# mLSTM scores of a tile: one computation for both scan directions, placed among the output-gate projections

**Profiler page.** How to read it: one execution, slowest core, us unless ns; L and a number is a source line. 1 busy time by engine, 2 the same in 40 slices (tenths; PEclk the granted TensorE clock), 3 DMA queues, 4 the chain that set the end, 5 groups by cost and what they waited for, 6 DMA issues and landing times.

```text
span 1228.1 us, 9884 instructions
## 1 busy us (share of the span) xinstructions
PE 1054.3 (86%) x3389; PEld 539.5 (44%) x3390; DVE 364.4 (30%) x614; ACT 231.4 (19%) x415; POOL 57.4 (5%) x93
## 2 busy tenths in 40 slices
PE   4698699999899999999885997459999999999960
PEld 1132245554345454845674454424444444444420
DVE  3925532222620420240355564501101101101107
ACT  3604011111100110111243132101111111111112
POOL 4000000000000000000001000010000000000012
PEclk9998899999999999798886998569999999999985
DMA  8913330332200101001203203628899999899425
GB/s 289 412 53 137 137 132 31 137 137 98 107 1 2 69 3 69 18 4 65 77 11 94 112 35 131 246 83 318 313 326 319 314 324 320 313 326 319 175 71 202
DMA packets 69745, 194.32 MB, mean 158 GB/s; under 512 B 3336, under 2 KB 4016, under 8 KB 66449
## 3 DMA queue, kind: packets, MB, share of 16 engines
q1 hardware_dynamic: 57210, 149.81, 34.4%
q0 software_dynamic: 8608, 30.39, 6.8%
q10 hardware_dynamic: 3896, 13.70, 2.8%
HBM read 174.98 MB, written 18.91 MB: 158 GB/s over the span
## 4 chain that ended last, share of the span: by engine, by line
PE 75%; DVE 13%; ACT 6%; issue 2%; DMA 1%; POOL 0%; SPq 0%; POOLq 0%; DVEq 0%; ACTq 0%
PE banks L1336 11%; PE banks L1652 9%; PE banks L1630 9%; PE banks L1635 9%; PE banks L1463 6%; PE banks L1311 5%; PE banks L1374 4%; PE banks L1558 4%; PE banks L1337 3%; PE banks L1611 1%; PE banks L1394 1%; PE banks L1261 1%; PE banks L1395 1%; PE banks L1435 1%; PE banks L1423 1%
## 5 line engine op out<-in xcount | busy, mean ns | idle before, releaser
L1336 PE MATMUL banks<-arena 128*128 128x512 f32 x320 | 164.2, 595 | 2.4 <-ACT arena L577 1.0
L1652 PE MATMUL banks<-arena 128*128 128x512 f32 x256 | 113.7, 597 | 11.3 <-ACT arena L759 11.3
L1630 PE MATMUL banks<-arena 128*128 128x512 f32 x256 | 115.6, 605 | 1.1 <-DVE arena L1185 1.1
L1635 PE MATMUL banks<-arena 128*128 128x512 f32 x256 | 112.5, 592 | 0.0
L1337 PEld LDWEIGHTS banks<-arena 128*128 128x128 f32 x320 | 60.8, 190 | 76.5 <-issue 76.5
L1311 PE MATMUL banks<-arena 128*128 128x512 f32 x128 | 59.8, 626 | 21.7 <-DVE arena L831 21.7
L1630 PEld LDWEIGHTS banks<-arena 128*128 128x128 f32 x256 | 49.6, 194 | 64.1 <-issue 64.1
L1652 PEld LDWEIGHTS banks<-arena 128*128 128x128 f32 x256 | 47.3, 190 | 68.2 <-issue 68.2
L1635 PEld LDWEIGHTS banks<-arena 128*128 128x128 f32 x256 | 48.6, 190 | 61.2 <-issue 61.2
L1197 DVE TENSOR_TENSOR arena<-banks,arena 128x512 f32<-128x512 f32 x16 | 11.1, 692 | 211.6 <-PE banks L1635 211.6
L1558 PE MATMUL banks<-arena 128*128 128x512 f32 x160 | 71.6, 606 | 1.7 <-DVE arena L1061 1.7
(11 more groups left out here) (344 smaller groups left out, 1090.2 us busy)
## 6 DMA issues: line engine op xcount, KB each, us to landing
arena<-in_w_gate SPq DMA_DIRECT2D x16, 2048.0 KB, 8.9
arena<-in_w_up SPq DMA_DIRECT2D x16, 2048.0 KB, 10.5
arena<-in_w_down SPq DMA_DIRECT2D x16, 2048.0 KB, 10.0
arena<-in_w_ada SPq DMA_DIRECT2D x12, 2048.0 KB, 10.1
arena<-in_w_in SPq DMA_DIRECT2D x7, 2048.0 KB, 10.0
expert_output<-arena ACTq DMA_DIRECT2D x16, 512.0 KB, 8.1
expert_output<-arena POOLq DMA_DIRECT2D x1, 4608.0 KB, 39.3
arena<-in_w_out SPq DMA_DIRECT2D x2, 2048.0 KB, 7.7
```

Of the source, the lines that this page charges most:

```text
L1336: M(ps[:, b, :], lhs, hT[:, k, CTX:TOK], start=k == 0, stop=k == KD - 1)
L1630: mm = M(ps[:, 2, :], xT[:, k, :], wg[:, k, :], start=k == 0, stop=k == KD - 1)
L1635: mm = M(ps[:, 3, :], xT[:, k, :], wu[:, k, :], start=k == 0, stop=k == KD - 1)
L1652: mm = M(ps[:, 5 + c, :], aT[:, k, :], wd[:, k, c * CH:(c + 1) * CH], start=k == 0, stop=k == FF // P - 1)
```

**Old kernel.**

| what | value |
|---|---|
| time, median of 3 runs | 1225.91 us (1224.93 to 1225.95) |
| profiled execution, its own time | 1229.99 us |
| its span | 1228.1 us |
| TensorE matmul busy | 1054.3 us, 86% |
| VectorE busy | 364.4 us, 30% |
| ScalarE busy | 231.4 us, 19% |
| chain that ended last, by engine | PE 75%, DVE 13%, ACT 6% |

**Task.**

```python
logd = jnp.where(lower, b[..., :, None] - b[..., None, :] + ig[..., None, :], -jnp.inf)
m = jnp.maximum(inter, jnp.max(logd, axis=-1))
s = jnp.einsum('bhjd,bhsd->bhjs', q, k) * jnp.exp(logd - m[..., None])
num = sc_inter[..., None] * jnp.einsum('bhjd,bhde->bhje', q, m_mat0) + jnp.einsum('bhjs,bhse->bhje', s, v)
...
m_mat = decay[..., None, None] * m_mat0 + jnp.einsum('bhs,bhsd,bhse->bhde', w, k, v)
...
h_f, (cf, nf, mf) = mlstm_scan(qh, kh, vh, g[:, 0], jax.nn.log_sigmoid(g[:, 1]), ...)
h_b, (cb, nb, mb) = mlstm_scan(rev(qh), rev(kh), rev(vh), rev(g[:, 2]), rev(jax.nn.log_sigmoid(g[:, 3])), ...)
```

**Patch.** The scores of a tile are computed right after that tile's output-gate group, in PSUM bank 0, copied by ScalarE to a new SBUF tile `qk_all` (over gate rows that are no longer read), and read from there in both directions. The score matmuls within the scan are gone, as is the multiplication's wait for them; before the first broadcast TensorE waits for the last copy, since both use bank 0.

```diff
+    qk_all = area(W0, NT, H, P)
...
+        act.wait_ge(S["m_ready"], 1)
         for n in range(NT, 2 * NT):
             values_gates(n)
+            t = n - NT
+            act.wait_ge(S["s_done"], t + 1)
+            link(A(qk_all[:, t], ps[:, 0, :].rearrange("p (h j) -> p h j", h=H), ACT.Copy), "s_read")
...
             dve.wait_ge(S["w_ready"], i + 1)
-            dve.wait_ge(S["s_done"], i + 1)
+            if i == 0:
+                dve.wait_ge(S["s_read"], NT)
...
-            link(TT(pbuf[:, i % 2], wbuf[:, i % 2], ps[:, 1, :].rearrange("p (h j) -> p h j", h=H), ALU.mult), "p_ready")
+            link(TT(pbuf[:, i % 2], wbuf[:, i % 2], qk_all[:, t], ALU.mult), "p_ready")
...
+        def scores(t):
+            if t:
+                pe.wait_ge(S["s_read"], t)
+            for h in range(H):
+                mm = M(ps[:, 0, h * P:(h + 1) * P], kT[:, h, t * P:(t + 1) * P], qT[:, h, t * P:(t + 1) * P],
+                       start=True, stop=True)
+            mm.then_inc(S["s_done"], 1)
...
         for n in range(NT, 2 * NT):
             token_group(n)
+            scores(n - NT)
...
-        def scores(i):
-            d, t = steps[i]
-            if i:
-                pe.wait_ge(S["p_ready"], i)
-            for h in range(H):
-                mm = M(ps[:, 1, h * P:(h + 1) * P], kT[:, h, t * P:(t + 1) * P], qT[:, h, t * P:(t + 1) * P],
-                       start=True, stop=True)
-            mm.then_inc(S["s_done"], 1)
-
+        pe.wait_ge(S["s_read"], NT)
         broadcast_m(0)
-        scores(0)
...
             mm.then_inc(S["intra_done"], 1)
-            if i + 1 < NSTEP:
-                scores(i + 1)
```

More of the change, by code:

```diff
@@ L282, in emit @@
         qrow_ready qc_done qc_read dec_done vo_done vo_read vones
-        bc_done e_ready w_ready s_done p_ready kw_ready inter_done inter_read intra_done num_ready upd_done st_ready
+        bc_done e_ready w_ready s_done s_read p_ready kw_ready inter_done inter_read intra_done num_ready upd_done st_ready
         mstate_t h_ready hsq hss hrs yml_ready yt_done yt_read wo_done wo_sq wo_ss wo_rs x2_sq x2_ss x2_rs h2_ready h2t_done h2t_read
```

**Outcome.** The edit hardly moved the run time (+0.37%).

The changed kernel takes 1230.12 us (median, 1228.35 to 1231.48) against 1225.93 us: ratio 1.0037, 95% interval 1.0024 to 1.005, that is 4.2 us more (2.9 to 6.1). The prediction said 1227.4 us and "within 0.2%" as the likeliest case. The same kernel in a later comparison, on another occasion: ratio 1.0024 (1.0014 to 1.0035), 2.9 us more. It is slower by about 3 to 4 us.

A forecast was written before the change was run, and what follows sets the result against it. TensorE was taken to set the pace in the output-gate projections, mostly VectorE and ScalarE in the scan. Adding 4.5 us and returning 3.3 gave +1.2, with second-step tenths about +1.5 us: 1227.4 us, range 1225.0 to 1230.0.

The forecast's parts named there:

- within 0.2%: Whole kernel: its time stays within 0.2% of the kernel before, given a chance of 0.65.
- took back 3.3 us: Scan: removing score groups from its chain returns 3.3 us, from the first, second and eighth steps.
- The price of the addition: Output-gate projections, where TensorE sets the pace: five added score groups at 0.89 us each add 4.5 us.
- "What comes back" in the first two steps: Scan's first two steps: score groups leaving the chain return 1.71 us in the first and 0.89 us in the second.
- the strongest way to a slower kernel: Scan's second step: emptier TensorE stays at slower clock, intra and update cost some 1.8 us more, 1229.2 us; slower overall 0.29.
- The 0.67 us of the eighth step: Scan's eighth step: state update starts 6.35 us after the multiplication instead of 5.68; removing the group returns 0.67 us at most.
- The middle steps: Scan's middle steps: 5.68 us from multiplication to state update, TensorE working beside; removing groups or reading SBUF returns nothing.

**Why the prediction was wrong.**

It said 1.5 us slower, and so no change that counts; the kernel is 3 to 4 us slower. The main cause: five score groups were put into a stretch in which TensorE works without a break, where they cost their full 4.52 us, and the ten taken out of the scan return almost nothing. With the ten removed and no group added anywhere, the scores being left out of the computation, the kernel took 1225.87 us against 1225.08, a ratio of 1.0 (0.9991 to 1.0009), where the prediction took back 3.3 us.

- **The price of the addition was right.** Five groups of 0.89 us were put at 4.5 us; two profiles of the changed kernel show 47.91 us instead of 43.39 from a mark ahead of the output-gate groups to the first broadcast. With every group computed twice, and the scan's code as before, the stage grew by 8.97 us and the total by 8.1 us (6.3 to 10.1); the scan took 67.73 us there instead of 69.23 and 68.51, which leaves 7.5 to 8.2 us of the stage and the scan together. With the groups computed once and the scan's code as before, the total rose by 7.2 us (5.6 to 8.9), more than the stage shows; that excess was located only in part (0.9 to 1.3 us in the profile of the first output projection), and it did not grow with the number of groups.
- **"What comes back" in the first two steps was the step that failed.** It counted 1.71 us for the first and 0.89 us for the second, the lengths of the score groups on the chain. From the first to the third multiplication by the scores, 11.61 and 11.62 us passed in two profiles before, and 10.62 and 10.64 after: 1.0 us instead of 2.6, and with the removal alone 10.99, 0.6 us. Even that is an upper reading: with ten groups in the scan and the added ones ahead of it, 11.34 and 10.84 us passed. The score groups of both steps did leave the chain. What took its place is the clock: the second step's `intra` went from 1.16 to 2.02 us, the broadcast ahead of it runs 2.00 us, and it now stands on the chain. In the kernel before, TensorE ran `intra`, scores, update and a broadcast in a row after its idle stretch and was at 2.4 GHz for the second step; with the scores gone it had done only `intra`, update and a broadcast by then, at 1.2 GHz throughout, and the clock rose during the second update. The lengths of the neighbours were taken as fixed while their engine lost work. The prediction named this course as the strongest way to a slower kernel, with 1229.2 us, but its sum put nothing for it.
- **What shows that it is the clock.** The second step's `intra` took 1.16 us in all four profiles of kernels with score groups in the scan, and 2.02 us in all three without them and with nothing in their place. With three matmuls whose result nobody reads put ahead of the first step of the changed kernel, the clock was up by the first `intra` (0.89 us), and the first two steps took 8.78 us instead of 10.62, the scan 65.89 instead of 67.76. In the total this could not be resolved (ratio 1.0028, 1.0016 to 1.004, against 1.0037 and 1.0024 without them). The Trainium skill, page "TensorE: Matmul & The Clock Gate", Part 1, puts it as "the default state is throttled, and activity releases the throttle"; the trace agrees, with a granted clock of 0.71 in the scan's 65 us where the fuller TensorE had 0.82 and, in a second profile, 0.87. What exactly delays the rise, the missing groups themselves or the moment at which the steps now start, these runs do not separate.
- **The 0.67 us of the eighth step were no property of that step.** The prediction took them back because the state update waited for TensorE there. In a second profile of the kernel before, that step took 7.20 us instead of 7.89, with no wait for TensorE. The new kernel has 7.20 us in both its profiles, so the term is 0.67 us or nothing, depending on the execution. And the last step lost 0.23 us (8.82 us against 8.59 from the ninth multiplication to the last numerators), with `inter` there at 1.2 GHz (2.06 us against 1.47).
- **The middle steps were right.** Their 5.68 us from multiplication to state update are VectorE's and ScalarE's; they are 5.67 us after, and reading the scores from SBUF changed nothing (0.69 us for the multiplication in both).

Sum by stages: +4.52 us in the projections; in the scan -1.47 us against one profile of the kernel before (69.23 to 67.76) and -0.75 us against the other (68.51); net +3.1 to +3.8 us, and measured were 4.2 (2.9 to 6.1) and 2.9 us (1.7 to 4.3). The error of the prediction lies in the 3.3 us that it took back, of which the traces show 0.75 to 1.47.

**What to carry to other kernels.**

Saving half of an engine's work is worth little where another engine sets the pace, and moving the other half to where this engine sets the pace costs it in full; compare the two places, not the two amounts. Matmuls that fill TensorE between dependent steps can pay back part of their cost by the clock (three useless ones more shortened the scan from 67.76 to 65.89 us in the profile, though the total did not resolve it): when they go, price the groups that stay at the lower clock as well. A wait that stands in only one step of many alike deserves a second profile before it is counted as a gain; here the scan with the same ten score groups took 67.73 to 69.23 us in four profiles of three kernels.

**What was not expected of the hardware.**

The gate matmuls, 80 of 16 columns ahead of everything that the change touches, took 13.91 to 13.96 us in all three profiles without early scores (two of the kernel before, one with the removal alone; granted clock 0.85 from 470 to 516 us) and 12.05 to 12.21 us in all five with them (0.89), though the code there is the same. With the other differences ahead of it, the changed kernel reached the table load 3.15 us earlier than the kernel before in their first profiles (548.26 and 551.41 us), and 2.4 us earlier in the second ones. That, and 1.6 us less behind the scan in the first pair, is why those two profiled spans stand in the wrong order. The timed executions do not follow it, since the changed kernel is the slower one in them, and no run here explains it; it stays open.
